# A streaming encoder layer on eight cores: the key norms' order, the planner's lags, and the forget logits in strips

## The chip, the cores and the metric

The kernel runs as one program on the 8 cores of one Trainium2 chip, each with its own share of the frames; no core waits for another. What counts is the device time of the slowest core in microseconds (us). The engines are TensorE (PE; its weight loads are PEld), VectorE (DVE), ScalarE (ACT), GpSimd (POOL) and SyncE (SP), which here only issues transfers.

## The reference, cut to what matters

One layer (DEPTH = 1) for 512 new frames of a prompt and 64 frames of a running stream with 1,024 cached ones, width 2,048, 8 heads of 128:

```python
h = _rmsnorm(x, norm_g) * (1 + scale) + shift          # scale, shift, gate from c @ w_ada
z = jnp.einsum('btd,de->bte', h, w_in)
q, k, v, f_logit, g_a, glu_in, g_b, m_a, m_b = jnp.split(z, _split_points(), axis=-1)
q = _rmsnorm(q.reshape(B, T, N_HEADS, HEAD_DIM), q_g)
k = _rmsnorm(k.reshape(B, T, N_HEADS, HEAD_DIM), k_g)
logf = jax.nn.log_sigmoid((f_logit + b_f).astype(jnp.float32))
...
s = q @ k.T * scale + (F_q - F_k), masked            # F = cumsum(logf) over all frames
attn = softmax(s) @ v
y_a = attn * jax.nn.silu(g_a)
u = ga_lin * jax.nn.sigmoid(ga_gate)
y_b = jax.nn.silu(_layernorm(conv31(u), ln_g, ln_b)) * jax.nn.silu(g_b)
merged = jax.nn.sigmoid(m_a) * (y_a @ w_oa) + jax.nn.sigmoid(m_b) * (y_b @ w_ob)
x = x + gate * (merged @ w_out)
```

All in float32. Keys, values, forget logs and the convolution's last rows are outputs too.

## The kernel before, in words

Seven cores take 74 prompt frames each and the eighth the sample; each sees a window of 512 frames and computes keys and values for all of it itself.

**The stream.** All large weights pass through the core once, as pieces of 128 x 1024 float32 (0.5 MB), in one list, `STREAM`, of 338 pieces. A ring of 12 buffers (`w_raw`) holds them; SyncE loads piece n when piece n - 12 has been used. Pieces 0 to 79 are `ada` (for scale and shift) and `kv0` (keys and values of the first heads). From `FIRST` = 80 on the list holds `chunk` pieces (q, ga, gl, gg, gb, ma, mb: input projections, 512 columns over 8 pieces, 6 matmuls a piece), `kv` pieces (later heads' keys and values, 24 matmuls a piece), `gate` pieces (no matmul; VectorE sums them, L888), then `pa`, `pb` and `out`.

**Splitting.** Except for ada and gate, each piece is split into two float32r parts: ScalarE copies it to `w_hi` (L702) and VectorE subtracts to get `w_lo` (L875, in place of the raw piece); TensorE makes three matmuls, hi x hi, hi x lo and lo x hi. The splits run up to four pieces ahead of the matmuls.

**The order between them.** `make_plan` writes four tables (`stages`, one an engine) that say after which piece each step of the attention, convolution and merge is put into an engine's queue. It counts TensorE's time alone: `busy` has 3 matmuls of 0.213 us for each 128 rows of a piece, plus what a step on TensorE costs. `follows(us, n)` gives the first piece by whose end that much TensorE time has been spent from piece n on; `begins(us, n)` is the same for other engines. Every queue is worked off in order, so a step that waits holds what stands behind it.

**A head t.** ScalarE squares the raw keys twice (`k_square`, L810, L811), VectorE subtracts (`k_square_low`, L1069), TensorE sums over the head's 128 dimensions (`k_sum`, L1333), ScalarE takes the root (L815), VectorE the reciprocal in two halves (`k_inverse`, L1076), the product (`k_norm`, L1083) and adds the cached keys (`k_join`, L1089, needs `past_k`). TensorE makes the scores (`scores`, L1352 to L1355), VectorE their maximum (L1093), ScalarE the exponential (L822), TensorE turns the probabilities (`turn_probs`, L1362), ScalarE and VectorE read them out as `p_t` (L829, L1114, L1115), TensorE turns the raw values (`turn v`, L1303) and VectorE adds the cached ones (`v_tok`, L1102, needs `past_v`), TensorE multiplies (`values`, L1371), VectorE scales (`attend`, L1123). There is one buffer each of past_k, past_v, kn, sq, probs and p_t, so head t + 1 reloads past_k after head t's scores and past_v after its values.

**GpSimd** runs the depthwise convolution of 31 taps in two halves (L680, L686), each released by `conv_in` (L1050). VectorE reads its result in `channel_tiles` (L1133).

**Forget logits.** The 8 columns of the forget projection are held as 16 (8 high, 8 low) in `wf`; behind the last kv0 piece TensorE makes 32 float32r matmuls of 16 rows (L1281), and the turn `f` (L1296) adds the two parts.

## Time and profile before

| | |
|---|---|
| median of 3 runs | 674.96 us (672.0 to 676.22) |
| profiled execution | 668.0 us |
| span of its slowest core (core 1) | 666.3 us |
| spans of the 8 cores | 653.1 to 666.3 us |
| TensorE, VectorE, ScalarE, GpSimd busy | 90%, 74%, 56%, 24% |
| moved by DMA | 192.53 MB, 289 GB/s in the mean |

The profiled execution lies 1.0% under the median. A matmul's record is longer than its share of the engine, since matmuls overlap; what a piece costs is read from the chain, where merged matmuls follow on each other. A float32 matmul leaves two records. The first 200 us are the ada and kv0 pieces and the first head's preparation; the attention of 8 heads lies between 200 and 496 us; the merge and output follow.

### The profile page before, as it was taken

Reading aid. Unit: us, or ns where it says so; the run is one execution under the profiler, and the core shown is the slowest. Engines: PE = TensorE matmul, PEld = TensorE weight load, DVE = VectorE, ACT = ScalarE, POOL = GpSimd, SP = SyncE. Lnnn points to the kernel's source line nnn. Section 1 sums busy time; section 2 is a strip of 40 time slices with the busy share of each in tenths; the row PEclk is TensorE's granted clock in tenths of the full one; section 3 lists DMA queues with packets and bytes.
Section 4 is the critical chain, followed back from the end, with each engine's and each line's share of the span. In section 5 each row is a group of like instructions: output and inputs, shape, how many; then the busy total and the mean of one; then the engine's idle time right before and its main releaser. Section 6 shows DMA issues by size and latency. Waiting matters only on the chain. (4 is left out here: it accounts for less than half of the span.)

```text
span 666.3 us, 8451 instructions; the slowest of 8 cores (653.1 to 666.3 us)
## 1 busy us (share of the span) xinstructions
PE 601.9 (90%) x3114; PEld 402.7 (60%) x3114; DVE 494.1 (74%) x535; ACT 374.4 (56%) x443; POOL 157.5 (24%) x146
## 2 busy tenths in 40 slices
PE   6479998999998998989779899699999999799987
PEld 4136666766676776666457576566666556456554
DVE  2633333337499877789986798878889798999896
ACT  4433333337747548274370766456678987576673
POOL 2000000000000000399993006999700000200000
PEclk9669999999999999999798999899999999999999
DMA  8999999999799999699685999566999999999994
GB/s 228 305 335 307 337 330 325 330 332 319 226 288 292 283 298 312 202 312 307 200 272 141 308 292 294 220 206 215 277 330 327 324 333 335 306 338 332 324 354 161
DMA packets 56937, 192.53 MB, mean 289 GB/s; under 512 B 9966, under 2 KB 10350, under 8 KB 56383
## 3 DMA queue, kind: packets, MB, share of 16 engines
q1 hardware_dynamic: 56896, 191.99, 90.5%
q8 instruction: 25, 0.41, 0.2%
q14 instruction: 16, 0.13, 0.1%
HBM read 190.62 MB, written 1.34 MB: 288 GB/s over the span
## 5 line engine op out<-in xcount | busy, mean ns | idle before, releaser
L875 DVE TENSOR_TENSOR w_lo<-w_raw,w_hi 128x1024 fp32r<-128x1024 f32 (+1 forms) x242 | 308.0, 1301 | 100.3 <-ACT w_hi L702 99.3
L702 ACT ACTIVATE w_hi<-w_raw 128x1024 fp32r<-128x1024 f32 (+1 forms) x242 | 248.5, 1049 | 166.6 <-DMA w_raw<-in_w 103.2
L680 POOL TENSOR_TENSOR taps<-ext,conv_w 128x296 f32<-128x296 f32 x62 | 71.3, 1151 | 326.2 <-DVE ext L1050 321.7
L1434 PE MATMUL ps<-w_hi,h_hi 128*74 128x512 f32 (+1 forms) x288 | 115.0, 399 | 1.6 <-DVE w_lo L875 1.6
L1434 PE MATMUL ps<-w_hi,h_lo 128*74 128x512 f32 (+1 forms) x288 | 113.3, 393 | 0.0
L1434 PE MATMUL ps<-w_lo,h_hi 128*74 128x512 f32 (+1 forms) x288 | 113.0, 393 | 0.0
L686 POOL TENSOR_TENSOR acc<-taps,acc 128x296 f32<-128x296 f32 x58 | 75.2, 1297 | 0.0
L1434 PEld LDWEIGHTS ps<-w_hi,h_hi 128*74 128x74 f32 (+1 forms) x288 | 42.9, 149 | 25.6 <-DVE w_lo L875 3.9
L1415 PE MATMUL ps<-h_hi,w_hi 128*128 128x512 f32 x144 | 57.1, 397 | 0.0
L1434 PEld LDWEIGHTS ps<-w_lo,h_hi 128*74 128x74 f32 (+1 forms) x288 | 42.7, 148 | 23.6
L1415 PE MATMUL ps<-h_hi,w_lo 128*128 128x512 f32 x144 | 56.2, 391 | 0.0
L1415 PE MATMUL ps<-h_lo,w_hi 128*128 128x512 f32 x144 | 56.1, 389 | 0.0
L1434 PEld LDWEIGHTS ps<-w_hi,h_lo 128*74 128x74 f32 (+1 forms) x288 | 42.8, 149 | 20.6
L1232 PE MATMUL ps<-w_raw,c_pad 128*32 128x256 f32 x512 | 38.8, 427 | 12.1 <-DMA w_raw<-in_w 10.7
L1261 PE MATMUL ps<-h_hi,w_hi 128*128 128x512 f32 x112 | 46.5, 416 | 0.0
L1261 PE MATMUL ps<-h_lo,w_hi 128*128 128x512 f32 x112 | 44.5, 397 | 0.0
L1261 PE MATMUL ps<-h_hi,w_lo 128*128 128x512 f32 x112 | 44.5, 397 | 0.0
L888 DVE SCALAR_TENSOR_TENSOR gate_acc<-w_raw,c_silu,gate_acc 128x1024 f32<-128x1024 f32 x30 | 43.5, 1450 | 0.0
L735 ACT ACTIVATE x_t<-x_t,shift_s,scale_c 128x448 f32<-128x448 f32 x16 | 12.2, 759 | 43.5 <-DVE scale_c L932 43.5
L1232 PEld LDWEIGHTS ps<-w_raw,c_pad 128*32 128x32 f32 x512 | 14.4, 117 | 35.1 <-DMA w_raw<-in_w 21.3
L1415 PEld LDWEIGHTS ps<-h_hi,w_hi 128*128 128x128 f32 x144 | 27.0, 188 | 6.1 <-issue 0.3
L1415 PEld LDWEIGHTS ps<-h_hi,w_lo 128*128 128x128 f32 x144 | 27.0, 188 | 5.8
(197 smaller groups left out, 787.4 us busy)
## 6 DMA issues: line engine op xcount, KB each, us to landing
w_raw<-in_w SPq DMA_DIRECT2D x322, 512.0 KB, 9.4
w_raw<-in_w_kv SPq DMA_DIRECT2D x16, 448.0 KB, 11.4
past_v<-in_past_v SPq DMA_DIRECT2D x8, 576.0 KB, 7.8
x_t<-in_x SPq DMA_DIRECT2D x4, 1024.0 KB, 11.9
past_k<-in_past_k SPq DMA_DIRECT2D x8, 512.0 KB, 8.2
x_own<-in_x_own SPq DMA_DIRECT2D x4, 128.0 KB
out_y<-y_out SPq DMA_DIRECT2D x4, 128.0 KB
ext<-in_state SPq DMA_DIRECT2D x1, 416.0 KB, 11.0
```

What stands on the lines that cost most here:

```text
L680: pool.tensor_tensor(taps[:, w % 2], ext[:, four, w:w + OWN], conv_w[:, four, w:w + 1].broadcast_to([P, HC, OWN]), ALU.mult).then_inc(conv ...
L686: pool.tensor_tensor(acc[:] if w < W else cv[:, four], taps[:, (w - 1) % 2], acc[:] if w > 1 else conv_w[:, four, W:W + 1].broadcast_to([P ...
L702: act.activation(w_hi[:, s % PARTS, 0:w], w_raw[:, n % RING, 0:w], ACT.Copy).then_inc(hi_ready, 1)
L735: act.activation(x_t[:, k, slots], x_t[:, k, slots], ACT.Identity, scale=scale_c[:, k:k + 1], bias=shift[:, k:k + 1]).then_inc(h_ready, 1)
L875: dve.tensor_tensor(w_lo[:, n % RING, 0:w], w_raw[:, n % RING, 0:w], w_hi[:, s % PARTS, 0:w].bitcast(F32), ALU.subtract).then_inc(lo_ready, 1)
L888: ins = dve.scalar_tensor_tensor(out=dst, in0=w_raw[:, n % RING], scalar=c_silu[:, k:k + 1], in1=dst, op0=ALU.mult, op1=ALU.add)
L1232: mm = pe.matmul(ps[TC * j:TC * (j + 1), B_SS, 0:2 * P], c_pad[:, CK * q + kk], w_raw[:, n % RING, 2 * P * j:2 * P * (j + 1)], start=(q == ...
L1261: mm = pe.matmul(ps[:, j], w[:, P * j:P * (j + 1)], x[:, k], start=(k == 0 and m == 0), stop=(k == KT - 1 and m == 2))
L1415: mm = pe.matmul(ps[:, B_KV], w[:, P * kk:P * (kk + 1)], x[:, k], start=(k == 0 and m == 0), stop=(k == KT - 1 and m == 2))
L1434: mm = pe.matmul(ps[0:WIN - first, chunk_bank(name, c)], x[:, k, first:WIN], w[:, CW * kk:CW * (kk + 1)], start=(k == 0 and m == 0), stop= ...
```

## The change

Three things are changed.

1. In the planner, the keys of head t + 1 are squared one piece after the norm of head t (`squares = n + 1`), no longer after the scores of head t; the norm itself still comes after the former head's scores (`start`).
2. Seven lags are longer: squares to sum 2.4 to 7 us of TensorE time (for t > 0), join to scores 3 to 6, exponential to turn_probs 4 to 6, turned probabilities to values 4 to 8; and for VectorE 0.6 to 2.5, 2 to 3.5 and 1 to 1.5. Since the norms start earlier, most of a head's steps come earlier as a whole.
3. The forget projection is no longer split. `wf` holds 16 tiles of 128 x 32 float32, zero but for 8 columns (GpSimd clears it). TensorE multiplies four of them at a time, each into its own 32 rows of the bank, in float32, with the high and the low part of h: again 32 matmuls. The turn `f` sums the four strips with a selecting matrix `pick_f`, which VectorE makes from the identity: four matmuls instead of eight.

```diff
--- before.py
+++ after.py
@@ -86,7 +86,6 @@
 
 
 F_HALF = WIN // 2
-F_ROWS = 2 * H
 B_KV, B_TURN, B_SC, B_SS = 2, 3, 4, 7
 B_AV = B_SC + 2
 B_K3 = KV0 - 1
@@ -221,7 +220,7 @@
         if name in ("ma", "mb"):
             at("act", n + 1, "merge_gate", name, c)
 
-    start, b, d = first + 1, bias, first
+    start, squares, b, d = first + 1, first + 1, bias, first
     kept = {}
 
     def keep(h, v, n):
@@ -233,26 +232,27 @@
             kept[h, v] = n + 2
 
     for t in range(H):
-        start = max(start, kept.get((t, 0), first))
-        at("act", start, "k_square", t)
+        n = max(squares, kept.get((t, 0), first))
+        at("act", n, "k_square", t)
         at("dve", start, "select", t)
-        n = begins(0.6, start - 1)
+        n = begins(2.5 if t else 0.6, n - 1)
         at("dve", n, "k_square_low", t)
-        n = follows(2.4, n)
+        n = follows(7 if t else 2.4, n)
         pe(n, 0.5, "k_sum", t)
         at("act", n + 1, "k_root", t)
-        n = begins(2, n)
+        n = begins(3.5 if t else 2, n)
         at("dve", n, "k_inverse", t, 0)
-        n = begins(1, n)
+        n = begins(1.5, n)
         at("dve", n, "k_inverse", t, 1)
-        n = begins(1, n)
+        n = max(begins(1, n), start)
         at("dve", n, "k_norm", t)
+        squares = n + 1
         keep(t + HEADS0, 0, n)
         n = begins(0.5, n)
         at("dve", n, "k_join", t)
         at("sp", n + 2, "store_k", t)
         at("sp", max(kept.get((t, 1), first), n), "store_v", t)
-        b = max(follows(3, n), queries[t // HC], bias, follows(2, d + 1))
+        b = max(follows(6 if t else 3, n), queries[t // HC], bias, follows(2, d + 1))
         pe(b, 2.3, "scores", t)
         at("sp", b + 1, "past_k", t + 1)
         at("dve", b + 1, "score_max", t)
@@ -262,11 +262,11 @@
         pe(n, 0.5, "turn", "v", t)
         at("dve", n + 1, "v_tok", t)
         keep(t + HEADS0, 1, n + 1)
-        n = max(follows(4, e), n + 1)
+        n = max(follows(6, e), n + 1)
         pe(n, 0.6, "turn_probs", t)
         at("act", n + 1, "probs_first", t)
         at("dve", n + 1, "probs_second", t)
-        d = max(follows(4, n + 1), gated[t // HC])
+        d = max(follows(8, n + 1), gated[t // HC])
         pe(d, 2.0, "values", t)
         at("sp", d + 1, "past_v", t + 1)
         at("dve", d + 1, "attend", t)
@@ -447,6 +447,7 @@
         gate_acc = place("gate_acc", [P, D], gate_at)
         ada_acc = place("ada_acc", [P, 2, 2, CW], gate_at)
         pick = sb("pick", [P, 2])
+        pick_f = sb("pick_f", [P, H])
         kv_at = room(4 * HEADS0 * 2 * WIN)
         kv_raw = place("kv_raw", [P, HEADS0, 2, WIN], kv_at)
         sq_x = place("sq_x", [P, 4, WIN], kv_at)
@@ -462,15 +463,15 @@
         pr_at = room(4 * KEYS)
         probs = place("probs", [P, KEYS], pr_at)
         mask_in = place("mask_in", [P, KEYS], pr_at)
-        f_rows = place("f_rows", [F_ROWS, WIN], pr_at)
+        f_rows = place("f_rows", [P, WIN], pr_at)
         pt_at = room(4 * KEY_T * OWN)
         p_t = place("p_t", [P, KEY_T, OWN], pt_at)
         wf_in = place("wf_in", [P, KT, H], pt_at)
 
-        wf = place("wf", [P, KT, F_ROWS], pt_at + 4 * KT * H, F32R)
+        wf = place("wf", [P, KT, TC], pt_at + 4 * KT * H)
         v_tok = sb("v_tok", [P, ST, P])
         kn_at = room(8 * WIN)
-        assert pt_at + 4 * KT * (H + F_ROWS) <= kn_at + 8 * WIN
+        assert pt_at + 4 * KT * (H + TC) <= kn_at + 8 * WIN
         kn = place("kn", [P, WIN], kn_at)
         sq = place("sq", [P, WIN], kn_at + 4 * WIN)
         sq_lo = place("sq_lo", [P, WIN], kn_at + 4 * WIN, F32R)
@@ -497,7 +498,8 @@
         rms_root, rstdx_ready, xn_ready = sem("rms_root"), sem("rstdx_ready"), sem("xn_ready")
         ada_step, mod_cols, mod_read, mod_ready = sem("ada_step"), sem("mod_cols"), sem("mod_read"), sem("mod_ready")
         h_ready, h_hi_ready, h_lo_ready = sem("h_ready"), sem("h_hi_ready"), sem("h_lo_ready")
-        wf_hi_ready, wf_ready, f_done, qgs_ready = sem("wf_hi_ready"), sem("wf_ready"), sem("f_done"), sem("qgs_ready")
+        wf_zeroed, picked = sem("wf_zeroed"), sem("picked")
+        wf_ready, f_done, qgs_ready = sem("wf_ready"), sem("f_done"), sem("qgs_ready")
         k0_kept, v0_kept, f_rows_ready = sem("k0_kept"), sem("v0_kept"), sem("f_rows_ready")
         zf_ready, f_act, logf_ready = sem("zf_ready"), sem("f_act"), sem("logf_ready")
         gp_done, gn_done, g_window, g_hi_ready, g_ready = sem("gp_done"), sem("gn_done"), sem("g_window"), sem("g_hi_ready"), sem("g_ready")
@@ -648,6 +650,7 @@
             pool.memset(causal[:], 0.0).then_inc(pool_step, 1)
             pool.memset(eps_c[:], EPS).then_inc(pool_step, 1)
             pool.memset(c_pad[:], 0.0).then_inc(padded, 1)
+            pool.memset(wf[:], 0.0).then_inc(wf_zeroed, 1)
             pool.memset(pick[:], 0.0).then_inc(padded, 1)
             pool.memset(ones_r[:].bitcast(F32), 1.0).then_inc(zeroed, 1)
             pool.memset(g_rows[:].bitcast(F32), 0.0).then_inc(zeroed, 1)
@@ -716,7 +719,8 @@
             act.wait_ge(x_summed, 1)
             act.activation(rstd_x[:], ps[:, B_KV], ACT.Sqrt, scale=1.0 / D, bias=eps_c[:]).then_inc(rms_root, 1)
             act.wait_ge(const_in, CONSTS)
-            act.activation(wf[:, :, 0:H], wf_in[:], ACT.Copy).then_inc(wf_hi_ready, 1)
+            act.wait_ge(wf_zeroed, 1)
+            act.activation(wf[:, :, 0:H], wf_in[:], ACT.Copy).then_inc(wf_ready, 1)
 
             act.wait_ge(zeroed, 2)
             act.wait_ge(gp_done, 1)
@@ -947,8 +951,8 @@
                     x_normed(0)
                     dve.wait_ge(const_in, CONSTS)
                     dve.tensor_scalar(q_gs[:], qk_g[:, 0:1], SCALE, None, ALU.mult).then_inc(qgs_ready, 1)
-                    dve.wait_ge(wf_hi_ready, 1)
-                    dve.tensor_tensor(wf[:, :, H:2 * H], wf_in[:], wf[:, :, 0:H].bitcast(F32), ALU.subtract).then_inc(wf_ready, 1)
+                    dve.wait_ge(masks_ready, 4)
+                    dve.tensor_reduce(pick_f[:], ident[:].rearrange("p (j h) -> p h j", j=P // TC)[:, 0:H], AX.X, ALU.add).then_inc(picked, 1)
                     dve.wait_ge(g_hi_ready, 1)
                     step(dve.tensor_copy(g_full[:].rearrange("p (b n) -> p b n", b=2), ps[0:H, 0:2]))
                     dve.tensor_tensor(g_rows[32:32 + H, WIN:KEYS], g_full[:, 0:PAST0], g_rows[0:H, WIN:KEYS].bitcast(F32), ALU.subtract).then_inc(g_ready, 1)
@@ -976,7 +980,7 @@
             for h in range(HEADS0):
                 dve.tensor_copy(kv_raw[:, h, 1], ps[:, 2 * h + 1]).then_inc(v0_kept, 1)
             dve.wait_ge(f_done, 1)
-            dve.tensor_copy(f_rows[:], ps[0:F_ROWS, B_SS]).then_inc(f_rows_ready, 1)
+            dve.tensor_copy(f_rows[:], ps[:, B_SS]).then_inc(f_rows_ready, 1)
 
             def stage(what, *arg):
                 if what == "forget_z":
@@ -1276,9 +1280,12 @@
                 first_keys(k, range(KV0))
             pe.wait_ge(wf_ready, 1)
             pe.wait_ge(mod_ready, GROUPS)
-            for k in range(KT):
+            strips = P // TC
+            for k0 in range(0, KT, strips):
                 for m, x in enumerate((h_hi, h_lo)):
-                    mm = pe.matmul(ps[0:F_ROWS, B_SS], wf[:, k], x[:, k], start=(k == 0 and m == 0), stop=(k == KT - 1 and m == 1))
+                    for j in range(strips):
+                        mm = pe.matmul(ps[TC * j:TC * (j + 1), B_SS], wf[:, k0 + j], x[:, k0 + j].bitcast(F32),
+                                       start=(k0 == 0 and m == 0), stop=(k0 == KT - strips and m == 1))
             mm.then_inc(f_done, 1)
 
             turns = [0]
@@ -1290,10 +1297,9 @@
                 if what == "f":
                     pe.wait_ge(f_rows_ready, 1)
                     pe.wait_ge(v0_kept, 2)
+                    pe.wait_ge(picked, 1)
                     for st in range(ST):
-
-                        for m in range(2):
-                            mm = pe.matmul(ps[:, B_TURN, H * st:H * (st + 1)], f_rows[:, P * st:P * (st + 1)], ident[0:F_ROWS, H * m:H * (m + 1)], start=(m == 0), stop=(m == 1))
+                        mm = pe.matmul(ps[:, B_TURN, H * st:H * (st + 1)], f_rows[:, P * st:P * (st + 1)], pick_f[:], start=True, stop=True)
                 elif what == "v":
                     if i < HEADS0:
                         pe.wait_ge(v0_kept, i + 1)
```

The pieces after which some steps are queued on TensorE, from the planner's tables before and after:

| step | before | after |
|---|---|---|
| k_sum 1, 2, 3, 4, 5, 6, 7 | 105, 122, 140, 157, 175, 192, 207 | 101, 115, 129, 143, 157, 178, 204 |
| scores 0 to 7 | 101, 119, 136, 154, 171, 189, 204, 218 | 101, 117, 131, 145, 159, 173, 192, 218 |
| turn_probs 0 to 7 | 108, 127, 143, 162, 178, 197, 209, 224 | 108, 123, 137, 151, 165, 179, 199, 225 |
| values 0 to 7 | 113, 129, 148, 164, 183, 199, 213, 228 | 115, 129, 143, 157, 171, 185, 204, 232 |
| conv_in 0, 1 (VectorE) | 134, 190 | 134, 190 |

On VectorE, from the join of head 3's keys (kn<-kn,past_k) to the maximum of its scores (stat_max), before:

```order
L1089 TENSOR_TENSOR kn<-kn,past_k 128x448
L875 TENSOR_TENSOR w_lo<-w_raw,w_hi 128x1024
L888 SCALAR_TENSOR_TENSOR gate_acc<-w_raw,c_silu,gate_acc 128x1024
L1026 TENSOR_SCALAR qn<-ps,q_gs 128x296
L875 TENSOR_TENSOR w_lo<-w_raw,w_hi 128x1024 x2
L1093 TENSOR_REDUCE stat_max<-ps 74x1
```

and after the change:

```order
L1093 TENSOR_TENSOR kn<-kn,past_k 128x448
L879 TENSOR_TENSOR w_lo<-w_raw,w_hi 128x1024 x2
L1073 TENSOR_TENSOR sq_lo<-sq,sq_hi 128x512
L879 TENSOR_TENSOR w_lo<-w_raw,w_hi 128x1024
L892 SCALAR_TENSOR_TENSOR gate_acc<-w_raw,c_silu,gate_acc 128x1024
L879 TENSOR_TENSOR w_lo<-w_raw,w_hi 128x1024
L1012 TENSOR_REDUCE q_sum<-z_sig 74x4
L1127 SCALAR_TENSOR_TENSOR y_a<-ps,stat_inv,y_a 74x128
L879 TENSOR_TENSOR w_lo<-w_raw,w_hi 128x1024
L892 SCALAR_TENSOR_TENSOR gate_acc<-w_raw,c_silu,gate_acc 128x1024
...
L1097 TENSOR_REDUCE stat_max<-ps 74x1
```

Between join and maximum stood three splits; now five, and the next head's low squares (sq_lo) stand there too.

On VectorE, from the end of head 3's values (y_a) to head 4's v_tok, before:

```order
L1123 SCALAR_TENSOR_TENSOR y_a<-ps,stat_inv,y_a 74x128
L1083 SCALAR_TENSOR_TENSOR kn<-kv_raw,qk_g,sq 128x512
L875 TENSOR_TENSOR w_lo<-w_raw,w_hi 128x1024
L888 SCALAR_TENSOR_TENSOR gate_acc<-w_raw,c_silu,gate_acc 128x1024
L1089 TENSOR_TENSOR kn<-kn,past_k 128x448
L875 TENSOR_TENSOR w_lo<-w_raw,w_hi 128x1024 x3
L888 SCALAR_TENSOR_TENSOR gate_acc<-w_raw,c_silu,gate_acc 128x1024
L875 TENSOR_TENSOR w_lo<-w_raw,w_hi 128x1024
L1093 TENSOR_REDUCE stat_max<-ps 74x1
...
L875 TENSOR_TENSOR w_lo<-w_raw,w_hi 128x1024
L1102 TENSOR_TENSOR v_tok<-ps,past_v 128x512
```

and after the change:

```order
L1127 SCALAR_TENSOR_TENSOR y_a<-ps,stat_inv,y_a 74x128
L879 TENSOR_TENSOR w_lo<-w_raw,w_hi 128x1024
L892 SCALAR_TENSOR_TENSOR gate_acc<-w_raw,c_silu,gate_acc 128x1024
L1097 TENSOR_REDUCE stat_max<-ps 74x1
L1098 TENSOR_SCALAR stat_neg<-stat_max 74x1
L1069 TENSOR_SCALAR sel<-ones,sel_col 128x74
L1080 RECIPROCAL sq<-sq 128x256
L879 TENSOR_TENSOR w_lo<-w_raw,w_hi 128x1024 x2
L1106 TENSOR_TENSOR v_tok<-ps,past_v 128x512
```

Six splits stood between them; now three.

## Rows read from the trace of the kernel before

**Rows 1.** Page, parts 1 and 2: TensorE's busy time and the DMA engines' slices.
```profile
PE 601.9 (90%) x3114; PEld 402.7 (60%) x3114; DVE 494.1 (74%) x535; ACT 374.4 (56%) x443; POOL 157.5 (24%) x146
DMA  8999999999799999699685999566999999999994
```

**Rows 2.** Busy time by stretch: us, PE, PEld, DVE, ACT, POOL (instructions), PEclk, DMA share, GB/s.
```profile
200.00:276.00 76.00, 71.45 (x345) 53.06 (x344) 64.39 (x72) 46.06 (x51) 0.00 (x0) 1.00 0.92 280
276.00:355.00 79.00, 67.25 (x309) 47.96 (x308) 68.19 (x64) 40.30 (x46) 75.85 (x62) 0.94 0.81 253
355.00:405.00 50.00, 46.74 (x223) 34.03 (x223) 39.51 (x43) 26.39 (x30) 0.45 (x1) 1.00 0.93 274
405.00:481.00 76.00, 69.71 (x337) 49.25 (x336) 63.96 (x59) 44.44 (x51) 72.46 (x62) 0.98 0.75 240
481.00:560.00 79.00, 77.43 (x356) 47.96 (x355) 69.67 (x68) 65.99 (x78) 0.00 (x0) 1.00 1.00 330
```

**Rows 3.** The chain that ended last: start us, us, engine and line, count.
```profile
376.46 1.40 PE ps L1434 x6
377.86 5.45 PE ps L1415 x24
389.48 2.11 PE ps L1371 x18
591.40 0.86 PE ps L1390 x2
```

**Rows 4.** TensorE's waits from 160 to 480 us: us, times, longest.
```profile
PE ps L1371 <- DVE p_t L1115: 12.6, 4, 5.1
PE ps L1333 <- DVE sq_lo L1069: 8.6, 4, 3.3
PE ps L1352 <- issue: 4.6, 1, 4.6
```

**Rows 5.** The timeline at three waits: start us, us, engine, line, idle before.
```profile
320.17 1.23 DVE L1089 TENSOR_TENSOR kn<-kn,past_k 128x448 f32<-128x448 f32 x1
321.50 1.16 PE L1352 MATMUL ps<-g_rows,sel 128*74 128x512 f32 x3 [4.58 <-issue]
339.83 0.74 PE L1362 MATMUL ps<-ident,probs 74*128 74x74 f32 x9
350.17 1.81 PE L1371 MATMUL ps<-v_tok,p_t 128*74 128x128 f32 x8 [4.07 <-DVE p_t L1115]
417.29 0.74 PE L1362 MATMUL ps<-ident,probs 74*128 74x74 f32 x9
428.64 1.77 PE L1371 MATMUL ps<-v_tok,p_t 128*74 128x128 f32 x8 [5.08 <-DVE p_t L1115]
```

**Rows 6.** Busy time by stretch (columns of Rows 2), where the clock was low.
```profile
319.70:326.40 6.70, 4.90 (x12) 2.14 (x12) 6.55 (x6) 1.15 (x1) 6.46 (x6) 0.50 0.54 162
428.90:432.30 3.40, 3.40 (x17) 3.09 (x16) 1.61 (x2) 0.00 (x0) 3.31 (x4) 0.50 0.00 0
```

**Rows 7.** Groups by line (busy us, mean ns): w_lo in 200:276, in 276:355; w_hi overall.
```profile
L875 DVE TENSOR_TENSOR w_lo<-w_raw,w_hi 128x1024 fp32r<-128x1024 f32 x29 | 34.7, 1210 | 11.3 <-ACT w_hi L702 11.1
L875 DVE TENSOR_TENSOR w_lo<-w_raw,w_hi 128x1024 fp32r<-128x1024 f32 x23 | 35.9, 1575 | 10.4 <-ACT w_hi L702 10.3
L702 ACT ACTIVATE w_hi<-w_raw 128x1024 fp32r<-128x1024 f32 (+1 forms) x242 | 248.5, 1049 | 166.6 <-DMA w_raw<-in_w 103.2 <-DMA w_raw<-in_w_kv 37.7 <-PE ps L1434 22.0
```

**Rows 8.** The tile past_v, its transfers from issue to landing.
```profile
DMA to landing us min/median/max: 4.6/7.8/10.9
```

**Rows 9.** Timeline of the ada strips; the forget logits' line (ns, first and last start us).
```profile
122.04 2.80 PE L1232 MATMUL ps<-w_raw,c_pad 128*32 128x256 f32 x48
L1281 PE MATMUL ps<-h_lo,wf x16: 388/389/397, 161.8 to 168.7; 128*16 128x512 f32 x16
```

**Rows 10.** The convolution's last additions (ns, first and last start us); timeline of their reader.
```profile
L686 POOL TENSOR_TENSOR cv<-taps,acc x2: 1617/1620/1622, 353.8 to 478.6; 128x296 f32<-128x296 f32 x2
497.76 1.25 DVE L1133 TENSOR_REDUCE ch_sum<-cv 128x74 f32<-128x592 f32 x1
```

## The prediction

> **What bounds the kernel now.** I read the page first, then a table of stretches, then TensorE's waits, then the moments at which it waited. TensorE is the busiest engine at 90% of the span, and the DMA engines are as full (digit 9) in 30 of the 40 slices [rows 1]. The table of stretches separates what the page mixes: from 200 to 481 us TensorE is idle for 4.6, 11.8, 3.3 and 6.3 us in the four stretches (26.0 in all), and the DMA share is 0.92, 0.81, 0.93 and 0.75; from 481 us on the DMA share is 1.00 [rows 2]. Multiplied out, the DMA engines are idle for 6.1 + 15.0 + 3.5 + 19.0 = 43.6 us before 481 us and not at all in the next 79. The two stretches with the emptiest DMA are those in which GpSimd convolves (75.9 and 72.5 us busy).
>
> Behind 481 us a piece of weights costs TensorE 1.40 us for six matmuls [rows 3]; its 0.5 MB take longer to arrive at the 330 GB/s of [rows 2] (0.524 MB / 330 = 1.59 us). So the end of the kernel follows the DMA stream, and only DMA idle time that is won back before 481 us shortens it. The ring holds 12 pieces, and a load is issued when TensorE (for a gate piece VectorE) has freed its buffer. TensorE is thus the engine to free, up to the 43.6 us.
>
> All of its idle time from 160 to 480 us has three causes, 25.8 us together: the values wait for turned probabilities (12.6), the sums of squares for the squares' low half (8.6), one head's scores for something the row calls "issue" (4.6) [rows 4]. In the third, VectorE joined the head's keys until 321.4 us and TensorE started at 321.50 [rows 5], so it is the keys. After the three gaps of over 4 us the granted clock is 0.50 for 6.7, 3.4 and 3.4 us (first and last in [rows 6]): of TensorE's two levels the lower, 1.2 GHz. Half of that work time is lost: 6.7 us, since those stretches are busy but for the first one's gap.
>
> **The steps that wait, one by one.** Durations: a piece of 24 matmuls 5.45 us, one of six 1.40 us, the values 2.11 us [rows 3]; the scores 2.3 (the planner's own figure, in the code).
> *Values.* Head 3: probabilities turned by 340.57 us, p_t read at 350.17, 9.6 us apart; one 24-matmul piece lay between, and the gap was 4.07. In the new order three small pieces, the turn of q and one big piece lie there: 4.2 + 0.3 + 5.45 = 9.9, gap gone. Head 5: 418.03 to 428.64 is 10.6 us; now 4.2 + 5.45 = 9.65 lie between, 1 us is left of 5.08 [rows 5].
> *Scores.* For head 3 the keys' join stood 4.2 us of matmuls (three pieces) before the scores; now two gates, four small and one big piece, 11.05 us. 6.9 us more against a gap of 4.58: gone.
> *Sums.* Lag from squares to sum 2.4 to 7 us, against a longest gap of 3.3 [rows 4]: gone.
> TensorE's own term is then 25.8 - 1.0 = 24.8, plus the clock's 6.7: **31.5 us**, the upper bound.
>
> **What takes from it.** (a) VectorE in the first convolution stretch is busy for 68.2 of 79 us [rows 2]; splitting a piece there takes it 1575 ns instead of 1210 [rows 7]. The new order puts a head every 14 pieces there instead of every 17 or 18, and moves no work off VectorE. Of the 11.8 + 5.0 (clock) that TensorE could win there at most VectorE's own 10.8 idle are to be had; I keep 8. In the other stretches VectorE has 11.6, 10.5 and 12.0 us idle, more than TensorE wants: 4.6, 3.3 and 6.3 + 1.7 - 1.0 are kept. Sum 22.9.
> (b) A wait comes nearer. past_v of a head is requested one piece after the values of the head before, and v_tok, on VectorE's queue, waits for it. For head 4 before: four small pieces, one big, scores and turn, 5.6 + 5.45 + 2.3 + 0.5 = 13.9 us; now three small pieces, scores and turn: 7.0. A landing takes 4.6 to 10.9 us, median 7.8 [rows 8]. So v_tok is late by 0 to 3.9 us, 0.8 by the median, in heads 1 to 5; behind it on VectorE stand the second reciprocal, the key norm and the splits of weights. Bounds 0 and 19.5 us of VectorE's time; I take 1.5 a head, half of it hidden by the splits that stand four pieces ahead: 3.8.
> (c) ScalarE now squares head t + 1 one step behind the norm of head t, so it stands still until a busy VectorE has come there, and VectorE's next split needs ScalarE's w_hi behind the squares. No row shows this wait. Lower bound 0 (the splits are ahead), upper one pair of squares and one w_hi: a w_hi of 1024 columns takes 1.05 us and two squares of 512 as much together, by their columns, 2.1 us a head, 10.5 for five [rows 7]; I take 0.5 a head, 2.5, since the splits' lead covers it where VectorE is not late.
> (d) Forget logits. Before: 16 pairs, the second of each from 161.8 to 168.7, 0.23 us a matmul, 7.3 us for 32 [rows 9]. The gate columns show strips of 32 columns in float32: 24 of 256 columns, 48 records, in 2.80 us (same rows), 0.117 each, so 0.23 for 512 columns and 32 x 0.23 = 7.5 us. In the Trainium skill, "FP8 and Floating Point Precision", TensorE Precision Notes, true FP32 is four passes; without a gain from strips that would be 32 x 4 x 0.23 = 29 us here, and by "TensorEngine Tiling (Array Packing)", Theoretical Speedup, four strips give up to 4x, which leads back to 7.3. The 2.80 us agree with the second. The turn of the logits halves from eight matmuls to four; 0 to 1 us, I take 0.5 gained. VectorE trades one small subtraction for one small reduction. The memset of wf on GpSimd and its copy stand where TensorE anyway waits for the norms' sum until 23.7 us.
> The stores of k and v and past_k keep room: a join asks for past_k 12 us of matmuls after its request, against the 10.9 us that a past_v of the same size takes at most.
> (e) The tail: the last head's values come four pieces later, still 40 pieces ahead of their readers. 0.
> Sum: 22.9 - 3.8 - 2.5 + 0.5 = **17 us**.
>
> The profiled execution took 668.0 us (span 666.3); the median shown is 674.96, 1.0% above. 17 off its own time leaves 651, off the median **658 us**. About 1% (6.7 us) is what a measurement of this kernel tells from no change.
>
> **Rivals.**
> 1. *The whole term is won.* VectorE's 45 idle us from 200 to 481 absorb (b) and (c), and no cover is lost: 25 to 31.5 won, 646. For it: no gap of [rows 4] is wider than its new lag. Against: VectorE is busy for 236 of those 281 us. 0.17.
> 2. *The wait only moves.* VectorE is the bound while GpSimd runs; TensorE now waits for w_lo instead of p_t. The stretches with GpSimd win nothing, the others 4.6 + 3.3, less (b) and (c): 1.6 + 0.5, so 673. By the Trainium skill, "SBUF — State Buffer", SBUF: two separate sides, GpSimd and a VectorE operation with two SBUF inputs take the shared port in turns, each for a whole instruction; [rows 7] agrees (1210 to 1575 ns). The convolution would then also lengthen: its second half ends at 480.2 us (478.6 + 1.6), and its reader on VectorE starts at 497.8 [rows 10]: 17 us of room, of which my forecast of the last stretch uses 7. 0.20.
> 3. *Slower: past_v blocks VectorE.* If v_tok is late by the full 3.9 us in five heads (19.5), (c) costs its 10.5, and neither finds cover since VectorE is full in the convolution stretch, TensorE falls back to a low clock there (another 6.7): 36.7 against 22.9 + 0.5, so 13 us longer: 688; it decides from about 24 us of such loss. Against it: the median landing is late by under 1 us. 0.08.
> 4. *Strips one after another.* Each then costs as the 0.86 us of an unstripped float32 matmul of 512 columns [rows 3]: 32 x 0.86 - 7.3 = 20 longer, 678 with the rest as forecast. [rows 9] speak against it. 0.03.
> 5. *The norms are planned early but run late*, since the order on ScalarE hangs on VectorE: the sums' gaps stay (8.6), the rest is won: 667. 0.07.
> The forecast keeps 0.45.
>
> **Numbers.** Predicted 658. The forecast's own range is 650 to 666 (17 us, give or take 8). Taking in rival 1 to 645 and rival 2 to 673 leaves the slower cases and the edges, 2 in 10, outside. Faster by over 1% (below 668.2): forecast 0.45, rival 1 0.17, most of rival 5 and part of rival 2, 0.09 in all: 0.71. Within 1%: 0.18. Slower: 0.11.
>
> **What would show it.** No TensorE gap over 1.5 us before p_t, sq_lo or the scores from 200 to 481 us; the granted clock 1.00 throughout; DMA share from 276 on near 0.9 in both convolution stretches; v_tok with an idle of 0.5 to 3 us put down to past_v in heads 1 to 5; the forget logits in 7 to 7.6 us; the tail's DMA share unchanged at 1.00. The prediction is wrong if TensorE's idle time reappears before w_lo, or if it vanishes and the end does not move, which would mean that the DMA stream was the bound before 481 us too.

## The result and the profile after

The changed kernel takes 665.76 us (median of 4 runs, 665.11 to 666.68) against 673.48 us for the kernel before in the same session (671.20 to 676.22): ratio 0.9885, 95% interval 0.984 to 0.993. That is 7.7 us or 1.15% faster, where 17 us were forecast. A second session gave 0.9877 (0.9857 to 0.9896). Every ratio is to the kernel before of the same session; its median was 673.5 and 674.1 us in two of the three later sessions and 667.6 us in the one of early_squares, first_squares, both_moves and split_in_two. In some runs one half of the chip worked at a lower granted clock and took some per cent longer; ratios leave these out, medians do not.

The two traces show less than the runs do. The profiled execution of before took 668.0 us, which is below all the other runs of that session (671.2 or more); that of after took 666.24. So where positions are compared below, two more traces of the old order stand beside the first (kernels from the experiments that run like it).

The page of after, busy time and DMA slices, as in [rows 1]:

```profile
PE 603.1 (91%) x3138; PEld 401.9 (60%) x3138; DVE 499.1 (75%) x535; ACT 372.6 (56%) x442; POOL 174.8 (26%) x147
DMA  8999999999799799989979989979968999999993
```

VectorE has as many instructions as before, and GpSimd one more (the memset of the weights' strips), but GpSimd is busy for 17.3 us longer. The holes of the DMA engines in the 20th to 22nd and the 26th to 28th slice (digits 5, 6 and 8) are gone or shallow (7), and a new one (6) stands in the 30th, from 482 to 498 us. Busy time by stretch of after, columns and stretches of [rows 2]:

```profile
200.00:276.00 76.00, 73.03 (x345) 53.32 (x344) 66.62 (x74) 47.19 (x55) 0.00 (x0) 0.98 0.93 274
276.00:355.00 79.00, 73.05 (x349) 53.37 (x348) 77.80 (x72) 44.32 (x51) 70.22 (x55) 0.94 0.92 273
355.00:405.00 50.00, 48.91 (x241) 36.92 (x240) 46.05 (x49) 25.80 (x29) 12.40 (x10) 1.00 0.95 293
405.00:481.00 76.00, 76.00 (x366) 52.06 (x365) 67.73 (x60) 54.39 (x61) 74.12 (x50) 1.00 0.95 284
481.00:560.00 79.00, 69.29 (x303) 42.92 (x302) 59.93 (x56) 54.54 (x64) 9.25 (x12) 0.94 0.89 289
```

Up to 481 us the change does what it was forecast to do: TensorE is busy for 271.0 of 281 us instead of 255.2, all of 405 to 481, and the DMA share rises from 0.81 to 0.92 and from 0.75 to 0.95. In the last row everything falls: TensorE from 77.4 to 69.3, DMA from 1.00 to 0.89. TensorE's waits in after, 160 to 480 us and then 480 to 500 us (us in total, times, longest):

```profile
PE ps L1309 <- DVEq L1056: 3.3, 1, 3.3
PE ps L1358 <- DVE g_rows L1006: 3.0, 1, 3.0
PE ps L1339 <- DVE sq_lo L1073: 2.6, 1, 2.6
PE ps L1358 <- DVE y_a L1127: 1.1, 1, 1.1
...
PE ps L1318 <- DVE ch_sum L1137: 7.8, 1, 7.8
```

None of the waits for turned probabilities of [rows 4] is left, and of the four waits for squares one; 25.8 us became 10.0. But a wait that before does not have at all is the longest: the sum over channels. The timeline there (start us, us; the chain ahead of it on GpSimd and VectorE) and the stretch behind it (columns as above):

```profile
489.98 0.81 POOL L689 TENSOR_TENSOR cv<-taps,acc 128x296 f32<-128x296 f32 x1
490.81 1.18 DVE L1137 TENSOR_REDUCE ch_sum<-cv 128x74 f32<-128x592 f32 x1 [8.42 <-POOL cv L689]
492.05 0.71 PE L1318 MATMUL ps<-ch_sum,ones 128*128 128x74 f32 x2 [7.80 <-DVE ch_sum L1137]
...
492.30:499.10 6.80, 6.80 (x19) 4.12 (x20) 6.14 (x8) 3.07 (x4) 0.00 (x0) 0.56 0.32 85
```

VectorE stands still for 8.42 us until GpSimd has made the convolution's last addition at 490.8, TensorE for 7.80 us until VectorE has summed it, and then TensorE, busy throughout, is granted 0.56 of its clock (nearly all of it at 1.2 GHz) for 6.8 us. In before [rows 10] the convolution was done at 480.2 and its reader came 17.6 us later. The wait is on all eight cores (3.1 to 7.8 us, seven of them 6.1 or more).

Over the eight cores, in us (worked out from the traces; the last two lines of the old order are experiments below):

```
                     start of piece            2nd half of the     reader on VectorE
                     217    233    end         convolution, ends   (median)
before               464.2  492.6  659.4       74.7-81.3, 477.0    489.3
old order + strips   469.4  497.7  665.4       74.3-80.9, 482.5    494.4
old order, late sum  469.2  497.6  664.9       74.2-81.2, 484.4    513.0
after                456.4  492.0  660.6       85.3-87.1, 490.4    490.4
```

At piece 217 the new order is 8 to 13 us ahead; at piece 233, behind the channels' sum, 1 to 6, and at the end 5 at most. The convolution's half itself has become 6 to 9 us longer (median 85.8 against 76.9 to 79.9). So the theory is: the longer lags, with the early squares, win what was forecast, and the channels' sum gives about half back, since its input on GpSimd comes later while TensorE comes sooner. Rivals: the DMA stream would have taken it back anyway; or the gain has another source, the strips or the early squares.

### The profile page after: what moved, and what is told of

Its sections match the earlier page's. It is cut to its first block, busy times and chain, and to the rows that moved or that the text cites. A ratio compares the mean times of both kernels' runs of the same rounds, so it can differ in the third digit from the quotient of the medians.

```text
span 664.5 us, 8501 instructions; the slowest of 8 cores (653.5 to 664.5 us)
## 1 busy us (share of the span) xinstructions
PE 603.1 (91%) x3138; PEld 401.9 (60%) x3138; DVE 499.1 (75%) x535; ACT 372.6 (56%) x442; POOL 174.8 (26%) x147
## 4 chain that ended last, share of the span: by engine, by line
PE 38%; DMA 24%; DVE 14%; POOL 13%; ACT 5%; issue 4%; SPq 1%; POOLq 0%; DVEq 0%; ACTq 0%
DMA w_raw<-in_w 21%; PE ps L1440 12%; DVE w_lo L879 7%; POOL acc L689 6%; POOL taps L683 6%; PE ps L1421 6%; PE ps L1265 6%; PE ps L1457 5%; ACT w_hi L705 3%; DMA x_t<-in_x 2%; DVE sq L1080 2%; PE ps L1470 2%; DVE gate_acc L892 1%; PE ps L1236 1%; PE ps L1361 1%
## 5 line engine op out<-in xcount | busy, mean ns | idle before, releaser
L879 DVE TENSOR_TENSOR w_lo<-w_raw,w_hi 128x1024 fp32r<-128x1024 f32 (+1 forms) x242 | 312.6, 1319 | 90.2 <-ACT w_hi L705 89.1
L683 POOL TENSOR_TENSOR taps<-ext,conv_w 128x296 f32<-128x296 f32 x62 | 79.5, 1283 | 319.2 <-DVE ext L1054 314.6
L1440 PE MATMUL ps<-w_hi,h_hi 128*74 128x512 f32 (+1 forms) x288 | 116.8, 406 | 1.9 <-DVE w_lo L879 1.9
L1440 PE MATMUL ps<-w_lo,h_hi 128*74 128x512 f32 (+1 forms) x288 | 114.6, 398 | 0.0
L689 POOL TENSOR_TENSOR acc<-taps,acc 128x296 f32<-128x296 f32 x58 | 84.7, 1460 | 0.0
L892 DVE SCALAR_TENSOR_TENSOR gate_acc<-w_raw,c_silu,gate_acc 128x1024 f32<-128x1024 f32 x30 | 41.9, 1395 | 0.0
```

What stands on the lines that cost most here:

```text
L683: pool.tensor_tensor(taps[:, w % 2], ext[:, four, w:w + OWN], conv_w[:, four, w:w + 1].broadcast_to([P, HC, OWN]), ALU.mult).then_inc(conv ...
L689: pool.tensor_tensor(acc[:] if w < W else cv[:, four], taps[:, (w - 1) % 2], acc[:] if w > 1 else conv_w[:, four, W:W + 1].broadcast_to([P ...
L879: dve.tensor_tensor(w_lo[:, n % RING, 0:w], w_raw[:, n % RING, 0:w], w_hi[:, s % PARTS, 0:w].bitcast(F32), ALU.subtract).then_inc(lo_ready, 1)
L892: ins = dve.scalar_tensor_tensor(out=dst, in0=w_raw[:, n % RING], scalar=c_silu[:, k:k + 1], in1=dst, op0=ALU.mult, op1=ALU.add)
L1440: mm = pe.matmul(ps[0:WIN - first, chunk_bank(name, c)], x[:, k, first:WIN], w[:, CW * kk:CW * (kk + 1)], start=(k == 0 and m == 0), stop= ...
```

## Which part of the change carries the gain

**Strips alone.** Edit: the planner of before, all else as in the change.

> The kernel before with the forget logits in float32 strips and nothing else. Theory: the strips cost what the two halves cost (8 groups of 4 matmuls, 6.9 to 7.5 us against 7.3) and their turn gains about 0.5 us, at a place (165 to 172 us) behind which TensorE waits again; so the ratio to the kernel before is 0.998 to 1.002. Rival (the strips carry the measured gain of 1.15%, by less work on ScalarE, VectorE or by an earlier convolution): 0.988 to 0.992.

Ratio 0.9985 (0.9967 to 1.0002), 672.19 us against 673.54: 1.0 us by the ratio, not told from nothing. The first theory stands. In the trace of after the forget logits are 64 records (two to a matmul) from 164.8 to 171.9, 7.1 us for 32 matmuls:

```profile
L1287 PE MATMUL ps<-h_hi,wf x32: 592/592/617, 164.8 to 170.4; 128*32 128x512 f32 x32
L1287 PE MATMUL ps<-h_lo,wf x32: 592/592/592, 165.7 to 171.3; 128*32 128x512 f32 x32
```

A record lasts 592 ns but four strips run at once: eight groups of four matmuls start 0.9 us apart.

**Order alone.** Edit: the forget logits of before, the planner of the change.

> The kernel before with the new lags and the early squares, the forget logits left as they were. Theory (the lags carry the gain and the convolution gives half of it back): ratio 0.987 to 0.991, like the whole change, with the wait for the channels' sum (6 to 8 us at about 490 us) and the wait of the first scores (3 us) both there. Rival (the strips carry it): ratio about 1.00.

Ratio 0.9897 (0.9874 to 0.9921), 667.62 us. Within the intervals that is the gain of the whole change, and both waits are there: 5.6 to 8.0 us for the channels' sum on the eight cores and 2.7 or 2.8 us at the first scores.

**Early squares without the longer lags.**

```
-        n = begins(2.5 if t else 0.6, n - 1)
+        n = begins(0.6, n - 1)
-        n = follows(7 if t else 2.4, n)          # squares to sum
+        n = follows(2.4, n)
...
-        d = max(follows(8, n + 1), gated[t // HC])
+        d = max(follows(4, n + 1), gated[t // HC])
```

> The changed kernel with all seven old lags (squares to sum 2.4, reciprocals 2 and 1, scores 3, turned probabilities 4, values 4) and only the early squares kept, so the heads still follow every 14 pieces. Theory (the longer lags are what ends the stalls; early squares alone only draw the heads together): TensorE waits for p_t and for the squares again, 15 to 25 us from 160 to 480 us, and the ratio to the kernel before is 0.995 to 1.010. Rival (the early squares alone carry the gain, since they take the norms out of the chain of a head): the stalls before p_t are under 5 us in all and the ratio is 0.985 to 0.990.

Ratio 1.0001 (0.9980 to 1.0022). As the theory has it, the early squares alone win nothing. The waits add up as it said (15 to 25 us), but they are not the ones it named: those for turned probabilities are nearly gone, as the rival said. TensorE's waits from 160 to 480 us in this kernel:

```profile
PE ps L1339 <- DVE sq_lo L1073: 18.3, 5, 4.8
PE ps L1377 <- DVE p_t L1119: 0.7, 2, 0.4
```

Drawing the heads together empties the wait for turned probabilities at the old lag (12.6 to 0.7 us) and doubles the one for squares (8.6 to 18.3). So with early squares the trace asks for a longer lag from squares to sum, and for hardly more from probabilities to values; which of the lags win the time was not tested. This run also shows that the convolution's new length does not need the longer lags: its second half takes 84.4 to 84.6 us on the eight cores at the old ones, and TensorE waits 0.9 to 1.6 us for the channels' sum on every core. The reverse, long lags with late squares, was not tried, nor was any of the seven lags alone; by the planner a head would then take 21 pieces instead of 17 or 18, and the last head's values would come at piece 262 instead of 228.

## Where the other half of the gain went

**The channels' sum later.** Edit to the change (twelve pieces later; the same in before as the control):

```
-    n = where["chunk", "ma", 1, 5]
+    n = where["chunk", "ma", 2, 1]
     at("dve", n, "channel_tiles", 0)
```

> The changed kernel with one edit: the channels' sum, its norm and tiles are planned from merge piece (a, 2, 1) on instead of (a, 1, 5), 12 pieces of weights later. Theory (GpSimd's second convolution half takes 85 to 87 us, ends at 490 us, and TensorE, which runs 8 to 16 us ahead of the kernel before by then, waits for it 6 to 8 us and works at its low clock for 6 to 10 us behind): the wait is gone, the low clock behind it too, and 6 to 10 us are won on the changed kernel, ratio to it 0.985 to 0.991 and to the kernel before 0.974 to 0.980. Rival (the end follows the DMA stream, which loses nothing by this wait since its ring is full): the wait goes, the end stays, ratio to the changed kernel 0.998 to 1.002, with a new wait for weights behind 490 us.

> The kernel before with that same edit and nothing else. Theory: the sum of the channels stood 17 us behind the end of its convolution there, nothing waits for it, so moving it gives nothing: ratio 0.997 to 1.003. Rival (the gain of the later place is one of its own, by a fuller or emptier VectorE around 490 us, and has nothing to do with the lags): the same 6 to 10 us are won here, ratio 0.985 to 0.991.

On the changed kernel: 657.99 us, ratio to before 0.9751 (0.9727 to 0.9776). On before: 673.73 us, 0.9997 (0.9978 to 1.0016). Both as the theory has it. Busy time by stretch, changed kernel with the later sum:

```profile
405.00:481.00 76.00, 75.75 (x363) 51.91 (x362) 67.09 (x61) 53.29 (x60) 73.75 (x50) 1.00 0.94 287
481.00:560.00 79.00, 75.62 (x335) 46.87 (x334) 71.68 (x61) 61.76 (x71) 19.56 (x14) 0.98 1.00 326
```

From 480 to 510 us TensorE has no wait on the core shown, the DMA share of the last row is back at 1.00, and piece 233 starts at 483.9 instead of 492.0 (medians), the end at 652.2 instead of 660.6. So the DMA stream did not take the gain back; it followed TensorE. The edit is worth nothing where the order has not yet been tightened, and 7 to 8 us where it has.

To compare the two directly, the changed kernel and this one ran once more on one chip:

> The changed kernel, unchanged, beside the next two on one chip. Both theories: ratio to the kernel before 0.986 to 0.991, with the wait of 3 to 8 us before the channels' sum.

> The changed kernel with the later channels' sum, a second time, on the chip of the run before. Theory: the later sum is worth 7 to 10 us, ratio to the kernel before 0.973 to 0.978, so 0.985 to 0.989 to the changed kernel. Rival (part of its lead was the chip it ran on): 0.991 or more to the changed kernel.

0.9877 (0.9857 to 0.9896) and 0.9764 (0.9740 to 0.9787), 665.55 and 658.42 us: 7.1 us or 1.1% between them, 0.9886 by the ratios. So with the later sum the whole change wins some 16 us: 2.49% of 673.54 is 16.8, 2.36% of 674.07 is 15.9, and by the medians alone it is 15.6 both times. This is the time of the slowest core. In the traces of the two kernels with the later sum the median end of a core comes 12.7 us earlier under the new order (652.2 against 664.9).

## Why the convolution took longer

Its additions and products on GpSimd come in a few fixed lengths. A stretch of its second half in after, GpSimd's timeline and then VectorE's (start us, us):

```profile
418.92 1.80 POOL L689 TENSOR_TENSOR acc<-taps,acc 128x296 f32<-128x296 f32 x1
420.80 1.55 POOL L683 TENSOR_TENSOR taps<-ext,conv_w 128x296 f32<-128x296 f32 x1
...
425.71 0.82 POOL L689 TENSOR_TENSOR acc<-taps,acc 128x296 f32<-128x296 f32 x1
426.61 6.77 POOL L683 TENSOR_TENSOR taps<-ext,conv_w 128x296 f32<-128x296 f32 x1
433.35 0.81 POOL L689 TENSOR_TENSOR acc<-taps,acc 128x296 f32<-128x296 f32 x1
434.23 0.69 POOL L683 TENSOR_TENSOR taps<-ext,conv_w 128x296 f32<-128x296 f32 x1
...
418.33 6.87 DVE L879 TENSOR_TENSOR w_lo<-w_raw,w_hi 128x1024 fp32r<-128x1024 f32 x4
...
426.48 3.48 DVE L879 TENSOR_TENSOR w_lo<-w_raw,w_hi 128x1024 fp32r<-128x1024 f32 x3
429.89 0.68 DVE L1073 TENSOR_TENSOR sq_lo<-sq,sq_hi 128x512 fp32r<-128x512 f32 x1
430.49 2.35 DVE L879 TENSOR_TENSOR w_lo<-w_raw,w_hi 128x1024 fp32r<-128x1024 f32 x2
```

From 434 us on, with VectorE idle, a product takes 0.69 us and an addition 0.82. From 418 to 425 they take 1.55 and 1.80, and the four subtractions of VectorE beside them 1.7 us each: the engines take turns, and one of each together takes 1.7 us, a little less than the two alone (1.15 and 0.69 or 0.82). From 426.5 VectorE's three subtractions take 1.16 us each, its own undisturbed length, the sq_lo 0.68 and two more again 1.2: six in a row without a turn for GpSimd, whose one product stands in the trace for 6.77 us. The Trainium skill, "SBUF — State Buffer", SBUF: two separate sides, has the pair of ports held for a whole instruction while the other engine is blocked; the rows agree with that, and the 6.77 us show that the blocked one may miss several turns.

In the second halves of before 27 to 30 of the 60 operations are undisturbed, and four of eight cores have one of 6.2 to 6.5 us (these four take 80.7 to 81.3 us for the half, the other four 74.7 to 76.6); in after it is 21 to 28, and every core has one or two of 4.5 to 7.6 us. With the early squares at the old lags no operation of that half is over 3 us and it still takes 84.5, so the ordinary turns alone can make it that long. If this is an exclusive turn, halving VectorE's instructions must shorten the convolution at the same work (edit abridged):

```
+    a = w // 2 if 134 <= n < 235 else 0
+    if a:
+        dve.tensor_tensor(w_lo[.., 0:a], w_raw[.., 0:a], w_hi[.., 0:a], subtract)
-    dve.tensor_tensor(w_lo[.., 0:w], w_raw[.., 0:w], w_hi[.., 0:w], subtract)
+    dve.tensor_tensor(w_lo[.., a:w], w_raw[.., a:w], w_hi[.., a:w], subtract)
```

> The changed kernel with each subtraction that makes a low half of weights (1024 columns, VectorE) issued as two of 512 columns, in pieces 134 to 234, beside which GpSimd convolves; the work is the same. Theory (a convolution step and a subtraction never run together; whichever comes second waits for the other's whole instruction, which is why convolution steps take 0.69 or 0.82 us alone and 1.55 or 1.80 us beside a subtraction): the long ones shorten to about 1.1 to 1.3 us, each half of the convolution takes 65 to 78 us instead of 83 to 87, the wait for the channels' sum at 490 us goes, and VectorE pays 5 to 12 us more in its busiest stretch (276 to 355 us), so TensorE's waits before 360 us grow; ratio to the kernel before 0.982 to 1.000. Rival (the two engines share bandwidth): the halves of the convolution stay at 83 to 87 us, each convolution step keeps its 1.55 or 1.80 us, and the wait at 490 us stays.

The halves of the convolution take 72.0 to 75.2 us on all cores instead of 82.7 to 87.1, and no core waits for the channels' sum. GpSimd's timeline in this kernel (core 3), then VectorE's:

```profile
436.19 1.01 POOL L683 TENSOR_TENSOR taps<-ext,conv_w 128x296 f32<-128x296 f32 x1
437.16 1.25 POOL L689 TENSOR_TENSOR acc<-taps,acc 128x296 f32<-128x296 f32 x1
440.36 7.12 POOL L683 TENSOR_TENSOR taps<-ext,conv_w 128x296 f32<-128x296 f32 x1
...
436.58 1.17 DVE L881 TENSOR_TENSOR w_lo<-w_raw,w_hi 128x512 fp32r<-128x512 f32 x1
437.67 1.29 DVE L882 TENSOR_TENSOR w_lo<-w_raw,w_hi 128x512 fp32r<-128x512 f32 x1
```

1.01 and 1.25 us instead of 1.55 and 1.80: turns of whole instructions, not shared bandwidth. The price is VectorE's: a piece now takes it 2.3 us there (436.58 to 438.88, where its next operation starts) instead of 1.7, since it gives way twice. The ratio is 1.0069 (1.0045 to 1.0093), slower than expected (0.982 to 1.000): the sign of the price was right and its size too small. In the stretch from 276 to 355 us TensorE is busy for 63.96 us with DMA at 0.77, against 73.05 and 0.92 in after. So I split only where VectorE has some idle time, in pieces 204 to 232:

> The changed kernel with the subtractions issued in two halves of 512 columns in pieces 204 to 232 only, beside the second half of the convolution, the channels' sum where the change left it. Theory (the first half was where splitting hurt, because VectorE is full there; in the second it has some 8 us idle): the second half of the convolution takes 71 to 77 us and ends at 474 to 480 us, the wait for the channels' sum goes, waits of 2 to 5 us in all for low halves come between 405 and 490 us, and the ratio to the kernel before is 0.978 to 0.987. Rival (splitting costs VectorE as much as it frees on GpSimd, here too): the wait for the channels' sum goes, but waits of 6 us or more for low halves or a gate of the convolution take its place, ratio 0.987 to 0.996.

The rival was right. The ratio is 0.9881 (0.9861 to 0.9901), the same as the change without it. The convolution's second half takes 72.0 to 79.6 us and ends at 479.4 (median), the wait for the channels' sum is gone on all cores, and these came in its place (400 to 500 us):

```profile
PE ps L1443 <- DVE w_lo L882: 6.1, 5, 1.7
PE ps L1317 <- DVE nat L1065: 1.1, 1, 1.1
```

What GpSimd got, VectorE lost. Only the planner's edit, which moves the reader and adds no work, is a gain. With the later sum the convolution's second half becomes longer still (86.5 to 97.0 us on the eight cores, end at 497.2 in the median). VectorE goes on with subtractions where it paused in after, which would explain it. The reader comes at 502.7, so in the median 5 us of room are left, and on the tightest core 1.0.

## Two of the new small waits

In after TensorE waits 3.0 us for g_rows at the first scores on every core, and 3.0 to 4.4 us behind the turn of u, where the turn of v of head 2 needs a bank that VectorE has yet to empty. VectorE's and ScalarE's timelines ahead of the first, and below them ScalarE's in before:

```profile
196.62 0.75 DVE L1087 SCALAR_TENSOR_TENSOR kn<-kv_raw,qk_g,sq 128x512 f32<-128x512 f32 x1 [0.16 <-DVE nat L1020]
200.08 1.23 DVE L879 TENSOR_TENSOR w_lo<-w_raw,w_hi 128x1024 fp32r<-128x1024 f32 x1 [2.71 <-ACT w_hi L705]
...
197.47 0.60 ACT L803 ACTIVATE kv_raw<-ps 128x512 f32<-128x512 f32 x1 [3.86 <-DVE kn L1087]
197.96 0.62 ACT L814 ACTIVATE sq<-kv_raw 128x512 f32<-128x512 f32 x1
198.48 0.62 ACT L815 ACTIVATE sq_hi<-kv_raw 128x512 fp32r<-128x512 f32 x1
...
192.19 0.60 ACT L799 ACTIVATE kv_raw<-ps 128x512 f32<-128x512 f32 x1 [3.34 <-DVE kn L1083]
```

ScalarE stood for 3.86 us until VectorE had normed head 0, and VectorE then 2.71 us for ScalarE's split. I put this down to head 1's squares, which now come behind that norm. But what stands there is the copy of head 3's raw keys into the buffer that the norm frees (kv_raw<-ps), and before has the same wait, 3.34 us; new are only the two squares behind it, 1.1 us together, and the norm itself, planned at piece 92 instead of 90. Two edits on top of the later sum:

```
-        squares = n + 1
+        squares = n + (1 if t else 3)
...
+        n += t == 2          # the turn of v (second kernel only)
```

> The changed kernel with the later channels' sum, and the squares of head 1 on ScalarE three pieces instead of one behind the norm of head 0. Theory (ScalarE stood before those squares at 197 us until VectorE had normed head 0, so the split behind them came late, VectorE stood for it and the bias of the forget gates came late to the first scores): TensorE's wait of 3.0 us before the scores of head 0 shrinks to under 1.5 us, and 1.5 to 4 us are won on the run with the later channels' sum alone (ratio to it 0.994 to 0.998; 0.969 to 0.973 to the kernel before). Rival (the bias is late by VectorE's own queue): the wait stays at 3.0 us and the ratio to the kernel before stays at 0.975.

> As the run before (later channels' sum, later squares of head 1), and the turn of v of head 2 one piece later, so that it no longer stands right behind the turn of u, whose bank VectorE must first empty. Theory: TensorE's wait of 3.0 to 4.2 us at 279 to 284 us goes, the low clock behind it (3.4 to 6.8 us) too, and the ratio to the kernel before is 0.965 to 0.971. Rival (VectorE is full in the stretch that follows, so the time comes back as a wait for low halves or squares between 300 and 360 us): the wait goes, another of the same size comes by 360 us, and nothing is won on the run before.

Ratios 0.9762 (0.9738 to 0.9786) and 0.9774 (0.9751 to 0.9797): neither wins on 0.9751 and 0.9764. The waits in the second kernel, 160 to 480 us:

```profile
PE ps L1359 <- DVE y_a L1128: 5.2, 3, 2.6
PE ps L1310 <- DVEq L1057: 3.0, 1, 3.0
PE ps L1340 <- DVE sq_lo L1074: 2.3, 1, 2.3
PE ps L1359 <- DVE g_rows L1007: 1.9, 1, 1.9
```

The wait for g_rows shrinks from 3.0 to 1.9 us only, and the one for the bank (L1310) stays at 3.0 us although its piece was moved. With head 1's squares moved (first_squares) ScalarE still stands before the copy of the keys, now for 4.62 us, and VectorE's idle behind it goes from 2.71 to 1.67:

```profile
194.11 0.60 ACT L803 ACTIVATE kv_raw<-ps 128x512 f32<-128x512 f32 x1 [4.62 <-DVE kn L1087]
195.69 1.22 DVE L879 TENSOR_TENSOR w_lo<-w_raw,w_hi 128x1024 fp32r<-128x1024 f32 x1 [1.67 <-ACT w_hi L705]
```

So the squares were 1.0 us of it, about as much as the wait for g_rows lost. Whether the later norm of head 0 makes the rest was not tested, and what holds VectorE at the bank is left open. Scores wait for y_a instead (5.2 us). With VectorE busy for 77.8 of 79 us from 276 to 355 us in after, it fits that a wait taken away there comes back under another name, but these two runs don't prove it.

## Why the prediction was right and where not

The direction held, and the measured 665.76 lies in the wide range (645 to 673) and, by 0.2 us, in the forecast's own (650 to 666). But the gain was less than half of the 17 us, and nothing in the sum allowed for the wait that took the rest, so that the time still fell into the narrow range is luck. Step by step:

- **TensorE's term (31.5).** The stalls that were to go went, all of [rows 4] but 2.6 us. What the step missed are new waits on VectorE: bank 3.3, g_rows 3.0, y_a 1.1. Net 25.8 to 10.0 up to 480 us on the slowest cores, 15.8 instead of 24.8. The 6.7 us of the clock did not come up to 481 us: the granted clock of the four stretches is 0.98, 0.94, 1.00 and 1.00 where before had 1.00, 0.94, 1.00 and 0.98, and in after it is low again behind the wait for the bank (0.71 from 282 to 285 us). The term was also too large by its own rows: half of the busy 4.90, 3.40 and 3.40 us is 5.9.
- **(a) VectorE's ceiling.** Right in kind: in 276 to 355 us VectorE used 9.6 of its 10.8 idle us (68.19 to 77.80), and TensorE was busy for 5.8 us more, at a clock no better (0.94), where I kept 8. VectorE also paid more for a split (1628 ns against the 1575 of [rows 7]).
- **(b) v_tok waits for past_v (3.8).** Did not happen: no v_tok waited on any of the eight cores. On the core shown the request stood 9.1 to 27.0 us ahead of v_tok on VectorE (244.23 to 253.35, 437.82 to 464.79), not the 7.0 of matmuls that I counted. I had left out the time in VectorE's own queue. The landings took 4.6 to 10.3 us:

```profile
DMA to landing us min/median/max: 4.6/6.9/10.3
```

- **(c) Squares behind the norm (2.5).** It occurs, on all eight cores, at the squares of heads 2 and 5, which never waited for a norm in before; ScalarE in after:

```profile
236.81 0.64 ACT L814 ACTIVATE sq<-kv_raw 128x512 f32<-128x512 f32 x1 [2.11 <-DVE kn L1087]
326.10 0.63 ACT L814 ACTIVATE sq<-kv_raw 128x512 f32<-128x512 f32 x1 [4.66 <-DVE kn L1087]
```

  VectorE then stood 1.09 us for its split behind the first (at 238.95) and not at all for one behind the second. With the 1.0 us behind head 1's squares that makes some 2.1 us of VectorE: the size was about right, but it came at three heads and not spread over five.
- **(d) Strips.** 7.1 us for 7 to 7.6; 1.0 us by the runs, not told from zero, for 0.5. The four passes of the Trainium skill, "FP8 and Floating Point Precision", TensorE Precision Notes, together with the four strips side by side fit the 7.1 us (32 x 4 x 0.23 / 4 = 7.4, an estimate).
- **(e) The tail at 0: the step that failed.** Nothing of the change lies there, but the channels' sum does. Under rival 2 I had written that the convolution would lengthen and that its reader had 17 us of room, "of which my forecast of the last stretch uses 7". That counted TensorE's lead of the last stretch alone. The lead adds up over all stretches (8 to 13 us at piece 217), and the convolution ended 6 to 13 us later (median 490.4 against 477.0 to 484.4). Both eat the same room. Moving the sum gave 7.1 us back (8.4 by the medians of the traces), and the gain was then some 16 us. That agrees with the forecast's 17 in size, though its terms did not come out as summed: less on the stalls, nothing on the clock, nothing lost on past_v. So the agreement is in part luck.

Of the signs named beforehand: the DMA share near 0.9 in both convolution stretches came (0.92, 0.95), as did the forget logits' time. The clock of 1.00 throughout, no gap over 1.5 us, the idle before v_tok and the tail at 1.00 did not.

## What to carry to other kernels

When an engine is freed of stalls, list each join with an engine whose own pace does not follow it, and compare the room there with the whole lead built up to that point, not with the last stretch's share. Here one line in a table, worth nothing before, doubled the gain after. A shortened gap on an engine that shares a resource with another also lengthens the other's work, so take such room off from both sides; and where both are full, splitting one's instructions only moves the wait.

## What was not expected of the hardware

An operation of GpSimd beside VectorE's subtractions does not only take turns (0.69 to 1.55 us): it can stand for 6.77 or 7.58 us while VectorE runs a row of six at full pace, at the same two places on several cores and also with halved instructions (7.12). In the trace of after both cases begin as VectorE starts on subtractions right behind an operation that reads PSUM (the copies of p_t, v_tok). What decides between turns and such a run is open; each costs the convolution some 5 to 6 us.
